# Hybrid decoder step on 8 cores: an early second weight slab, upper passes first, and an unsplit last slab

### What does this kernel compute?

```python
u = rmsnorm(h, norm_mix_g)
z = u @ w_in                        # 2048 x 3584: q | k | v | xr | gr
attn = windowed_attention(q, k, v)  # window 128, sinks, relative bias
xc = causal_conv(xr, conv_w, conv_b)          # width 4
hr = rg_lru(xc, ...)                # gates, then a scan over time
rec = hr * gelu(gr)
h = h + concat(rmsnorm(attn), rmsnorm(rec)) @ w_out
hid = square(relu(rmsnorm(h, norm_mlp_g) @ w_up))
h = h + hid @ w_down
y = rmsnorm(h, final_norm_g)
```

### What was edited?

- Loading: the first x tile comes before slab 0, and slab 1 comes after the second x tile, not behind all eight.
- The first projection (`xr_first`) takes slab 1 (`kv_first`) in after its first quarter. Its convolution work on ScalarE and VectorE is moved ahead of the loop.
- Every later `xr` runs all upper passes and then all lower ones, except for the last block. `spread_r`, `bias_rows`, `gates(0)` and `gates(1)` are put within these passes.
- A new semaphore `hi_used` counts the end of a slab's upper passes. `high` waits for it and for `lo_ready`, not for `slab_used`.
- `input_sums` is moved to between upper and lower passes of slab 4, and more `high` and `low` calls stand ahead of the waits of block 1.
- The last slab isn't split: four plain float32 matmuls use `w_raw` against an unsplit `hid_w`.

```diff
-GATES_AFTER = [0, 4, 3] + [2] * (NB - 3)
+GATES_AFTER = [0, 0, 3] + [2] * (NB - 3)
+S_SUMS = X_SLAB[1] - 1
+S_EARLY = X_SLAB[1] + 2
-    return list(range(X_SLAB[n] + (2 if n else S_START), X_SLAB[n + 1] + 2))
+    return list(range(S_EARLY + 1 if n == 1 else X_SLAB[n] + 2, X_SLAB[n + 1] + 2))
+def nth(s):
+    return 2 - s if s < 2 else s + 1
@@ SyncE
-        sp.dma_start(w_raw[0][:, 0:half], weights[0, :, 0:half]).then_inc(first_landed, 16)
         for i in range(KT // XG):
             sp.dma_start(x_raw[...], x_t[...]).then_inc(x_landed[i], 16)
+            if i == 0:
+                sp.dma_start(w_raw[0][:, 0:half], weights[0, :, 0:half]).then_inc(first_landed, 16)
             if i == 1:
+                slab_load(1)
+            if i == 2:
                 sp.dma_start(w_raw[0][:, half:], weights[0, :, half:]).then_inc(slab_landed[0], 16)
-        slab_load(1)
@@ TensorE
+        def xr_first():
+            for k0 in range(0, KT, KS):
...
+                if k0 == 0:
+                    kv_first()
+            ins.then_inc(slab_used, 1)
+            step = KS if n == NB - 1 else KT
+            pe.wait_ge(hi_ready, s + 1)
+            for k0 in range(0, KT, step):
+                for w, xs in ((hi, (x_hi, x_lo)), (lo, (x_hi,))):
+                    if k0 == 0 and w is lo:
+                        pe.wait_ge(lo_ready, s + 1)
...
+                        if w is hi and n == 1 and k == KS:
+                            spread_r()
+                        if w is hi and n == 1 and k == 2 * KS:
+                            bias_rows()
+                        if w is lo and n == 1 and k == KS:
+                            gates(0)
+                        if w is hi and n == 2 and k == KS:
+                            gates(1)
@@ rows
                 if w is wl:
+                    ins.then_inc(hi_used, 1)
+                    if s == S_SUMS:
+                        input_sums()
                     pe.wait_ge(lo_ready, s + 1)
+        def rows_whole(s, bank):
+            pe.wait_ge(hid_w_ready, 1)
+            pe.wait_ge(slab_landed[PLACE[s]], 16 * (TURN[s] + 1))
+            for j in range(KS):
+                ins = nc.tensor.matmul(ps[0:OWN, bank, :], hid_w[:, j, :], w_raw[PLACE[s]][:, j * CB:(j + 1) * CB],
+                                       start=False, stop=j == KS - 1)
+            ins.then_inc(slab_used, 1)
@@ ScalarE
         def high(s):
-            if s >= SLABS:
+            if s >= SLABS - 1:
...
-                act.wait_ge(slab_used, s - HI_RING + 1)
+                act.wait_ge(hi_used, nth(s - HI_RING))
+                act.wait_ge(lo_ready, nth(s - HI_RING))
...
-        high(4)
-        root(0, r_tm[:, 0, :], r_tm[:, 1, :])
-        high(5)
-        act.wait_ge(r_spread, 1)
-        A(rb[:, 0:PREV0], ps[:, 2, 0:PREV0], ACT.Copy)
-        A(rb[:, PREV0:T], ps[:, 3, 0:T - PREV0], ACT.Copy).then_inc(rb_ready, 1)
+        high(5)
+        high(6)
+        root(0, r_tm[:, 0, :], r_tm[:, 1, :])
+        high(7)
...
+        tm_evacuate(G_KV)
+        act.wait_ge(r_spread, 1)
+        A(rb[:, 0:PREV0], ps[:, 2, 0:PREV0], ACT.Copy)
+        A(rb[:, PREV0:T], ps[:, 3, 0:T - PREV0], ACT.Copy).then_inc(rb_ready, 1)
+        tap0(0)
+        for n in range(1, NB):
...
+            high(ahead.pop(0))
+            tau_root(n - 1)
+            if n == 1:
                 high(ahead.pop(0))
+                high(ahead.pop(0))
@@ VectorE
-        low(1)
         low(2)
         dve.wait_ge(x_squared, 2)
         step(add_squares(SQ, SQ))
+        dve.wait_ge(x_squared, 3)
+        step(add_squares(SQ, 2 * SQ))
         low(3)
-        for i in (2, 3):
-            dve.wait_ge(x_squared, i + 1)
-            step(add_squares(SQ, i * SQ))
-        low(4)
+        dve.wait_ge(x_squared, 4)
+        step(add_squares(SQ, 3 * SQ))
         step(add_squares(2, 2))
         add_squares(1, 1).then_inc(x_whole, 1)
+        low(4)
```

More of the change, by code:

```diff
@@ L118 @@
 XG = 2
-S_START = 6
+S_SUMS = X_SLAB[1] - 1
+S_EARLY = X_SLAB[1] + 2
 X_HALF = KT // 2
@@ L330, in hymba_core @@
     stat = small("stat", [6, PAIRS + 1])
+    hid_w = small("hid_w", [KS, OWN])
     o = small("o", [HEADS, OWN])
@@ L351, in hymba_core @@
     h_landed, gain_landed, kv_stored, stored = sem("h_landed"), sem("gain_landed"), sem("kv_stored"), sem("stored")
-    hi_ready, lo_ready, slab_used = sem("hi_ready"), sem("lo_ready"), sem("slab_used")
+    hi_ready, lo_ready, hi_used, slab_used = sem("hi_ready"), sem("lo_ready"), sem("hi_used"), sem("slab_used")
     first_landed, hi_half, lo_half, raw_out = sem("first_landed"), sem("hi_half"), sem("lo_half"), sem("raw_out")
@@ L372, in hymba_core @@
     h_squared, h_turned, u_gained, u_hi_ready, u_lo_ready = sem("h_squared"), sem("h_turned"), sem("u_gained"), sem("u_hi_ready"), sem("u_lo_ready")
-    r_ready = sem("r_ready")
+    r_ready, hid_w_ready = sem("r_ready"), sem("hid_w_ready")
     hid_squared, hid_turned, hid_hi_ready, hid_lo_ready = sem("hid_squared"), sem("hid_turned"), sem("hid_hi_ready"), sem("hid_lo_ready")
@@ L404, in slab_load @@
             if BEFORE[s] is not None:
-                sp.wait_ge(slab_used, BEFORE[s] + 1)
+                sp.wait_ge(slab_used, nth(BEFORE[s]))
             elif s == S_FROM_ATT:
@@ L478, in _ @@
     def _(pe):
[L479 to L485, removed]
-            for k0 in range(0, KT, KS):
[L487 to L492, removed]
+        def xr_first():
+            for k0 in range(0, KT, KS):
+                for w, xs in ((w_hi[0], (x_hi, x_lo)), (w_lo[0], (x_hi,))):
+                    if k0 == 0:
+                        pe.wait_ge(hi_half if w is w_hi[0] else lo_half, 1)
+                    elif k0 == X_HALF:
+                        pe.wait_ge(hi_ready if w is w_hi[0] else lo_ready, 2)
                     for k in range(k0, k0 + KS):
-                        if n == 0 and w is hi:
+                        if w is w_hi[0]:
                             pe.wait_ge(xhi_ready, k + 1)
@@ L500, in xr @@
                                                        x[:, k, half * HALF:(half + 1) * HALF],
-                                                       start=k == 0 and x is x_hi and w is hi, stop=k == KT - 1 and w is lo)
+                                                       start=k == 0 and x is x_hi and w is w_hi[0], stop=k == KT - 1 and w is w_lo[0])
+                    if k == KT - 1 and w is w_hi[0]:
+                        ins.then_inc(hi_used, 1)
+                if k0 == 0:
+                    kv_first()
@@ new lines, in xr_first, with xr @@
+            ins.then_inc(slab_used, 1)
+        def xr(n):
+            if n == 0:
+                xr_first()
+                return
+            s = X_SLAB[n]
+            if n == 1:
+                pe.wait_ge(raw_out, 1)
+            else:
+                pe.wait_ge(xp_ready, n)
+            hi, lo = w_hi[s % HI_RING], w_lo[PLACE[s]]
+            step = KS if n == NB - 1 else KT
[4 more added lines that the diff above has]
+                        pe.wait_ge(lo_ready, s + 1)
+                    for k in range(k0, k0 + step):
+                        for x in xs:
+                            for half in range(2):
+                                ins = nc.tensor.matmul(ps[:, half, 0:HALF], w[:, k * P:(k + 1) * P],
+                                                       x[:, k, half * HALF:(half + 1) * HALF],
+                                                       start=k == 0 and x is x_hi and w is hi, stop=k == KT - 1 and w is lo)
+                        if w is hi and k == KT - 1:
+                            ins.then_inc(hi_used, 1)
+                        if w is hi and n == 1 and k == KS:
[6 more added lines that the diff above has]
+                            gates(1)
@@ L502, in xr @@
                 if n == NB - 1 and k < KT - 1:
                     ins.then_inc(x_used, 1)
[L504 to L508, removed]
             ins.then_inc(slab_used, 1)
@@ L523, in rows, with kv_first @@
                                                    stop=last and j == KS - 1 and w is wl)
+            ins.then_inc(slab_used, 1)
[5 more added lines that the diff above has]
+                                       start=False, stop=j == KS - 1)
+            ins.then_inc(slab_used, 1)
+        def kv_first():
+            k0, wh, wl = 0, w_hi[1], w_lo[1]
+            pe.wait_ge(hi_ready, 1)
+            for w in (wh, wl):
+                if w is wl:
+                    pe.wait_ge(lo_ready, 1)
+                for bank, t0, t1 in ((6, PREV0, OWN0), (7, OWN0, T)):
+                    for j in range(KS):
+                        for x in (x_hi, x_lo) if w is wh else (x_hi,):
+                            ins = nc.tensor.matmul(ps[0:t1 - t0, bank, :], x[:, k0 + j, t0:t1], w[:, j * CB:(j + 1) * CB],
+                                                   start=j == 0 and w is wh and x is x_hi, stop=False)
+                    if w is wh and bank == 7:
+                        ins.then_inc(hi_used, 1)
```

(74 more changed lines are left out.)

### What did one profiled run look like?

One profiled execution on the slowest core, in us unless ns is written; L12 is line 12 of the kernel. 1 busy time (PEld: TensorE's weight loads), 2 busy tenths in 40 slices (PEclk: granted clock), 3 DMA queues, 4 the chain that ended last, 5 costly groups with the idle time before them and its releaser, 6 DMA issues.

```text
span 672.1 us, 7715 instructions; the slowest of 8 cores (650.5 to 672.1 us)
## 1 busy us (share of the span) xinstructions
PE 633.7 (94%) x3053; PEld 430.7 (64%) x3053; DVE 522.7 (78%) x511; ACT 442.2 (66%) x375; POOL 0.2 (0%) x4
## 2 busy tenths in 40 slices
PE   2979969999999998999999999999999999999994
PEld 2858749789879864566666666666666666554562
DVE  4783585677574889999988989898888878677683
ACT  4762655755836876677777777777767666656562
POOL 0000000000000000000000000000000000000000
PEclk9997868888878998999999999999999999999798
DMA  8989456932546898979999999999999999999971
GB/s 255 300 298 266 159 130 200 325 129 75 192 167 216 299 334 275 334 276 328 341 329 345 340 338 334 332 348 340 336 333 334 336 348 341 325 345 327 348 278 35
DMA packets 30149, 189.74 MB, mean 282 GB/s; under 512 B 3705, under 2 KB 6497, under 8 KB 8153
## 3 DMA queue, kind: packets, MB, share of 16 engines
q1 hardware_dynamic: 29166, 188.22, 83.5%
q10 hardware_dynamic: 948, 1.04, 0.5%
HBM read 187.69 MB, written 1.80 MB: 282 GB/s over the span
## 4 chain that ended last, share of the span: by engine, by line
PE 70%; DMA 13%; DVE 8%; ACT 4%; SPq 2%; issue 1%; DVEq 0%; ACTq 0%
PE ps L521 52%; DMA w_raw<-weights 13%; PE ps L499 13%; DVE w_lo L1004 4%; PE ps L582 2%; ACT w_hi L765 2%; DVE x_raw L1057 1%; PE ps L619 1%; SPq L425 1%; PE ps L714 1%; SPq L427 0%; DVE xp L1132 0%; ACT L830 0%; SPq L433 0%; DVE h L1275 0%
## 5 line engine op out<-in xcount | busy, mean ns | idle before, releaser
L1004 DVE TENSOR_TENSOR w_lo<-w_raw,w_hi 128x2048 fp32r<-128x2048 f32 x171 | 390.2, 2289 | 66.6 <-ACT w_hi L765 65.9
L765 ACT ACTIVATE w_hi<-w_raw 128x2048 fp32r<-128x2048 f32 x171 | 325.8, 1914 | 104.9 <-PE ps L521 70.1
L521 PE MATMUL ps<-w_hi,hid_hi 128*72 128x512 f32 x256 | 101.6, 397 | 0.8 <-ACT w_hi L765 0.8
L521 PE MATMUL ps<-w_hi,hid_lo 128*72 128x512 f32 x256 | 101.5, 396 | 0.0
L521 PE MATMUL ps<-w_hi,u_hi 128*72 128x512 f32 x256 | 101.3, 396 | 0.0
L521 PE MATMUL ps<-w_hi,u_lo 128*72 128x512 f32 x256 | 100.3, 392 | 0.0
L521 PE MATMUL ps<-w_lo,hid_hi 128*72 128x512 f32 x256 | 70.6, 398 | 1.7 <-DVE w_lo L1004 1.7
L499 PE MATMUL ps<-x_hi,w_hi 128*128 128x268 f32 x256 | 58.7, 314 | 13.3 <-ACT w_hi L784 13.0
L521 PE MATMUL ps<-w_lo,u_hi 128*72 128x512 f32 x256 | 69.5, 393 | 0.0
L499 PE MATMUL ps<-x_lo,w_hi 128*128 128x268 f32 x256 | 56.7, 306 | 0.0
L499 PEld LDWEIGHTS ps<-x_hi,w_hi 128*128 128x128 f32 x256 | 45.6, 215 | 15.2 <-ACT w_hi L784 13.0
(11 more groups left out here) (209 smaller groups left out, 540.7 us busy)
## 6 DMA issues: line engine op xcount, KB each, us to landing
w_raw<-weights SPq DMA_DIRECT2D x171, 1024.0 KB, 17.7
x_raw<-x_t SPq DMA_DIRECT2D x8, 536.0 KB, 11.3
w_raw<-weights SPq DMA_DIRECT2D x2, 512.0 KB, 9.2
gate_w<-w_gates ACTq DMA_DIRECT2D x6, 128.0 KB, 6.3
h<-x_own SPq DMA_DIRECT2D x1, 576.0 KB
gy_dram<-gy SPq DMA_DIRECT2D x1, 512.0 KB
bias_p<-gy_dram SPq DMA_DIRECT2D x8, 48.0 KB
y<-h SPq DMA_DIRECT2D x1, 324.0 KB
```

The costliest lines, as they stand in the source:

```text
L521: ins = nc.tensor.matmul(ps[0:t1 - t0, bank, :], x[:, k0 + j, t0:t1], w[:, j * CB:(j + 1) * CB], start=first and j == 0 and w is wh and x ...
L765: A(w_hi[s % HI_RING][:, :], w_raw[PLACE[s]][:, :], ACT.Copy).then_inc(hi_ready, 1)
L1004: v.tensor_tensor(w_lo[p][:, :], w_raw[p][:, :], w_hi[s % HI_RING][:, :].bitcast(F32), ALU.subtract).then_inc(lo_ready, 1)
```

### How fast was the old version?

| | |
|---|---|
| profiled execution, time | 674.1 us |
| its span, slowest core (4) | 672.1 us |
| spans of cores 0 to 7 | 653.3, 650.5, 668.9, 669.7, 672.1, 668.3, 653.6, 651.7 us |
| mean granted TensorE clock of cores 0 to 7 | 0.980, 0.983, 0.937, 0.934, 0.934, 0.938, 0.978, 0.982 |
| core 4, TensorE busy | 633.7 us (94%) |
| core 4, VectorE, ScalarE busy | 522.7, 442.2 us |
| DMA rate over the span | 282 GB/s; 337 GB/s from 300 to 600 us |

### What happened to the run time?

Faster: a run takes 4.4% less time than it did.

| | before | after |
|---|---|---|
| time, median (lowest to highest) | 674.11 us (673.62 to 674.66) | 644.83 us (643.08 to 645.74) |
| ratio, 95% interval | | 0.956 (0.952 to 0.960) |
| profiled execution: time, span of the slowest core | 674.1, 672.1 us | 643.1, 640.8 us |
| spans of cores 0, 1, 6, 7, mean | 652.3 us | 638.8 us |
| spans of cores 2 to 5, mean | 669.8 us | 638.2 us |

The number has two parts. Cores 0, 1, 6 and 7 had the full clock for most of both profiled executions, and they end 13.5 us sooner. Cores 2 to 5 end 31.5 us sooner; in its profiled execution, the kernel before stood under a reduced clock there.

A forecast was written before the change was run, and what follows sets the result against it. TensorE was taken to bound the slowest cores. Removed waits 4.1 + 5.3, slow matmuls 1.8 + 1.3, sums 0.9 and slab 1 1.5, less 0.5 for the last slab, made 14.4 us: 659.3 us, range 652 to 667.

The forecast's parts named there:

- TensorE bounds the kernel: Slowest cores: TensorE busy 633.7 of 672.1 us on core 4; its gains in the first 200 us should reach the end.
- The first idle time: TensorE's wait for the summed squares: 4.1 us removed, plus 1.8 for slow matmuls after it and 0.9 for the sums.
- The second idle time: TensorE's wait for the high part of a q slab: 5.3 us removed, plus 1.3 for slow matmuls after it.
- Slab 1 within the first projection: First projection: slab 1 fills early gaps and the slow first matmuls, an estimated gain of 1.5 us.
- the order of passes: Later in the projection: upper before lower passes worth nothing, since TensorE waits for no low part there.
- The last slab: Last slab: four unsplit float32 matmuls replace twelve; saved splitting is no gain there, so a cost of 0.5 us.
- The sum of 14.4 us: Whole kernel: 4.1 + 5.3 + 1.8 + 1.3 + 0.9 + 1.5 - 0.5 us gained, giving 659.3 us.
- The clock: Cores 2 to 5: about 0.8 of the clock for some 160 us; leaves the range open both ways.
- a longer stretch: Cores 2 to 5: fuller start keeps the reduced clock 90 us longer, losing 17 us, 676 us; slower given 0.05.

The follow-up runs named there:

- later comparison: The changed kernel, unaltered, timed again beside the kernel before: 646.07 us, ratio 0.9801 (0.9783 to 0.9819); also called the second comparison.

### Why was the prediction right on the waits and wrong on the clock?

The measured 29.3 us are two things. About 13 us are mainly TensorE's idle time and its slow restarts, which the change removes (these two alone gave 10.5 us); the kernel before and the changed one, timed again with all cores near the full clock, took about 659 and 646.1 us (ratio 0.980, 0.978 to 0.982). The other 16 us are a stretch from 61 to about 221 us in which cores 2 to 5 of the kernel before had only 0.81 of the clock, and which the changed kernel didn't show. The later comparison doesn't have them.

- **TensorE bounds the kernel, and what it wins early reaches the end: right.** On cores 0, 1, 6 and 7, which weren't under 0.81, the last gates matmuls came 13.4 us sooner (226.6 to 213.2 us on core 0) and these cores ended 13.5 us sooner on average.
- **The first idle time, 4.1 + 1.8 + 0.9 = 6.8 us: right.** With the last additions ahead of the low part of slab 4 and the sums inside that slab, and nothing else, the kernel before gained 6.5 us (4.2 to 8.6). Put back into the changed kernel, the idle time (3.2 us there) cost it 5.8 us.
- **The second idle time, 5.3 + 1.3 = 6.6 us: the mechanism was right, the term too large.** Splitting slabs sooner around block 1 alone gave 3.8 us (2.7 to 4.7): waits of 1.5 us for the next low part and 1.2 us for the convolution came in its place, and the clock still fell to 0.50. The changed kernel keeps 1.75 us of such a wait, without the fall. I had counted the wait as if nothing stood behind it.
- **Slab 1 within the first projection 1.5 us, the order of passes nothing: the first near, the second wrong.** Both idle times taken out gave 10.5 us of the 13.1, so these parts and the last slab are worth 2.6 us together. Slab 1 and the new order of loading were not tried alone. Beside the kernel with both idle times taken out, the changed kernel's first matmul comes 1.9 us sooner and its sums 1.3 us sooner, averaged over the eight cores. The order was not worth nothing: with the passes of each `xr` mixed again, the changed kernel waits 1.7 us for the low part of slab 10, and its last gates matmuls come 3.1 us later on average, beside the profile of the later comparison. I looked for such a wait in the kernel before and found none. It isn't there either with both idle times out, where the gates of block 1 stand ahead of that `xr`, which starts at 85.9 us on core 4; in the changed kernel they stand within it, and with mixed passes it starts at 80.0 us.
- **The last slab costs 0.5 us: right.** Four float32 matmuls took 3.45 us, where a split slab takes 2.91 us. No run put the split slab back.
- **The sum of 14.4 us: near, where the clock is the same.** It stands just above the interval of the second comparison, 11.9 to 14.3 us. Some of that is luck: the second idle time was counted 2.8 us too high, and the order of passes, counted as nothing, made up for part of it.
- **The clock: here the prediction failed.** I wrote that "the clock there is reduced anyway" and carried 0.81 on cores 2 to 5 over to the changed kernel; the clock moved my range only in words, and only a longer stretch was priced (676 us). The rows had the other side ready: on core 0 the same kernel did the same work at 1.00 and ended 18.8 us sooner. Without the stretch the kernel before ends near 655 us by these rows, and near 660 us as measured later, so the changed one had to be expected at 641 to 646 us in that case. The range of 652 to 667 us left it out. That case came: cores 2 to 5 of the changed kernel had 0.987 to 0.991.

What sets off the 0.81 stretch isn't known. It began within a microsecond on all four cores, 4 to 5 us after they had returned from half clock, which made the idle time suspect. But the other four cores had such an idle time (3.4 to 4.9 us) and half clock too, in the same execution, without the stretch. With that idle time and half clock put back into the changed kernel, all cores stayed at 0.979 or more in four executions. With the mixed passes put back there was no stretch in the profile, though one of four executions had 0.941 on two cores. And the kernel before itself, with both, ran at 0.975 to 0.985 on all cores in 11 of 17 later executions; in three of the others two cores had 0.935 to 0.944, about the mean clock of cores 2 to 5 in the first profile, and in three cores 4 to 7 had 0.806 to 0.869. So neither feature is enough. That none of 14 executions of kernels with unmixed passes had such cores, and 8 of 33 later executions of kernels with mixed passes had, shows no cause either: two of the mixed kernels had none in four executions each. Whether the change makes such a stretch rarer stays open.

The Trainium skill, "TensorE: Matmul & The Clock Gate", section "Seeing it yourself", tells of a peak-current limiter that takes a whole die to 13/16 of the clock (81.2%) soon after a third core of the die starts dense matmuls, and holds it there while the load lasts. The level agrees with the 0.81 here. Its reach doesn't, as only two cores of each die had it, and all eight cores of the changed kernel ran dense matmuls at 0.98 to 1.00 from 100 to 200 us. A whole die had it in a later execution of the kernel before, where cores 4 to 7 had 0.806 to 0.812 on mean.

### What carries over to other kernels?

Where cores that do the same work show different granted clocks, price the change twice, once with the lower clock kept and once with the higher clock on all cores, and let the range hold both. Check a large gain by timing both kernels again: here 29 us became 13. And a wait that is removed is worth its length less the wait that stands next behind it; after the first one is gone, look again at each operand that TensorE will now ask for sooner.

### What did the runs show of the hardware?

- Four float32 matmuls of 72 x 512 outputs took 3.45 us, 1.2 times the 2.91 us of the twelve matmuls of the split form, and need neither `high` nor `low`.
